# One subtraction of 2048 columns instead of two of 1024 for the rests of a weight stripe

**Profiler page.** The page is one execution under the profiler, slowest core; times in us unless marked ns, Lnnn a source line. Parts: engine busy times, 40 slices in busy tenths (PEclk is TensorE's granted clock), DMA queues, the critical chain, the costliest instruction groups (busy, mean ns, idle before and its releaser), DMA issues. The chain is left out here.

```text
span 4019.3 us, 70034 instructions
## 1 busy us (share of the span) xinstructions
PE 3858.8 (96%) x26200; PEld 3682.5 (92%) x26200; DVE 3058.9 (76%) x4100; ACT 1421.3 (35%) x2062; POOL 1526.2 (38%) x1285
## 2 busy tenths in 40 slices
PE   7999999999999896999999999999999999999997
PEld 7999988999999774989899999999999999999997
DVE  6875167777777433878679999999987888888887
ACT  5884122222222222223333333333333333333332
POOL 0000022333323122234215556656566555555551
PEclk9999999999999898999999999999999999999999
DMA  7988888999999897889679889888899999999996
GB/s 268 344 312 299 288 290 329 349 370 377 361 368 372 296 378 278 295 316 353 252 262 335 327 324 331 314 299 306 296 410 334 337 346 345 345 345 340 347 345 255
DMA packets 333939, 1310.11 MB, mean 326 GB/s; under 512 B 46800, under 2 KB 103280, under 8 KB 264192
## 3 DMA queue, kind: packets, MB, share of 16 engines
q1 hardware_dynamic: 201616, 646.09, 43.7%
q0 software_dynamic: 106800, 629.71, 42.6%
q10 hardware_dynamic: 25344, 31.99, 2.2%
HBM read 1237.86 MB, written 69.77 MB: 325 GB/s over the span
## 5 line engine op out<-in xcount | busy, mean ns | idle before, releaser
L130 PE MATMUL acc<-x_hi,w_hi 128*128 128x448 f32 x1296 | 476.7, 368 | 11.6 <-DVE w_lo L119 7.0
L114 ACT ACTIVATE w_hi<-w_raw 128x1024 fp32r<-128x1024 f32 x242 | 256.1, 1060 | 627.2 <-DMA w_raw<-in_w_gate 269.2
L130 PE MATMUL acc<-x_lo,w_hi 128*128 128x448 f32 x1296 | 474.6, 366 | 0.0
L130 PE MATMUL acc<-x_hi,w_lo 128*128 128x448 f32 x1296 | 474.5, 366 | 0.0
L2405 POOL DMA_INDIRECT routes_scratch<-gate_sums,route x320 | 381.0, 1191 | 149.2 <-issue 89.8
L119 DVE TENSOR_TENSOR w_lo<-w_raw,w_hi 128x1024 fp32r<-128x1024 f32 x242 | 295.3, 1222 | 164.2 <-ACT w_hi L114 163.4
L2816 POOL TENSOR_TENSOR tile_full<-act_and_gate 128x320 f32<-128x320 f32 x120 | 318.9, 2657 | 243.1 <-DVE tile_lo L2920 195.8
L2172 ACT ACTIVATE w_hi_a<-w_raw 128x1024 fp32r<-128x1024 f32 x270 | 278.8, 1057 | 290.7 <-PE acc L2990 244.2
L2190 PE MATMUL acc<-h_hi,w_hi_b 128*128 128x320 f32 (+1 forms) x1152 | 367.5, 319 | 14.5 <-DVE w_lo_b L2180 14.5
L2190 PE MATMUL acc<-h_hi,w_hi_a 128*128 128x320 f32 (+1 forms) x1152 | 367.6, 319 | 6.3 <-DVE w_lo_a L2180 5.6
L2190 PE MATMUL acc<-h_lo,w_hi_b 128*128 128x320 f32 (+1 forms) x1152 | 365.9, 318 | 0.0
(11 more groups left out here) (525 smaller groups left out, 10408.9 us busy)
## 6 DMA issues: line engine op xcount, KB each, us to landing
w_raw<-in_w_peer_u SPq DMA_DIRECT2D x256, 512.0 KB, 5.4
w_raw<-in_w_peer_v SPq DMA_DIRECT2D x256, 512.0 KB, 5.7
w_first<-in_w_gate SPq DMA_DIRECT2D x96, 512.0 KB, 4.8
w_raw<-in_w_gate SPq DMA_DIRECT2D x96, 512.0 KB, 7.1
w_first<-in_w_z SPq DMA_DIRECT2D x66, 512.0 KB, 5.2
w_raw<-in_w_z SPq DMA_DIRECT2D x66, 512.0 KB, 7.9
k_ring<-in_cache_k SPq DMA_DIRECT2D x64, 512.0 KB, 7.6
v_ring<-in_cache_v POOLq DMA_DIRECT2D x64, 512.0 KB, 8.6
```

Source lines behind the costliest of these rows:

```text
L114: nc.scalar.activation(w_hi[:, j % 4, :], raw[:, j % 4, :], ACT.Copy).then_inc(q["hi"], 1)
L130: last = nc.tensor.matmul(dst, l_, r_[:, cc, 0:cn], start=(cc == first and p_ == 0), stop=(cc == last_c and p_ == 2))
```

**Starting point.**

- median of 3 runs: 4005.16 us (4003.31 to 4030.86)
- the profiled execution: 4020.99 us, span 4019.3 us
- TensorE (PE) busy: 3858.8 us, 96%
- VectorE (DVE) busy: 3058.9 us, 76%
- ScalarE (ACT) busy: 1421.3 us, 35%
- GpSimd (POOL) busy: 1526.2 us, 38%
- rests of both tables and the queries: 542 records of 1024 columns, mean 1224 ns, 641.4 us
- queries and table u, table v: from about 1945 to 3200 us, and from there to 3990 us

**Computes.**

```python
q = (xt @ w_q).reshape(n, PEER_HEADS, 2, PEER_HALF)
s = jnp.einsum('nhpd,hpkd->nhpk', q, subkeys, preferred_element_type=F32)
s_top, i_top = lax.top_k(s, PEER_TOPK)
...
gate = jax.nn.softmax(best, axis=-1).astype(h.dtype)
...
a = jax.nn.gelu(jnp.einsum('ted,td->te', u[ib], xb), approximate=False)
return jnp.einsum('te,ted->td', gb * a, v[ib])
```

**Modification.** VectorE waits until ScalarE has rounded both halves of the stripe, subtracts both in one operation over 2 x 1024 columns, and then counts two half stripes at once. The first two halves of table v have code of their own and stay as they were.

```diff
         def split_lo(dve, i, s, q):
 
-            for h in range(2):
-                j = 2 * s + h
-                dve.wait_ge(q["hi"], 4 * i + j + 1)
-                hi, lo = slot(j)
-                nc.vector.tensor_tensor(lo, raw[:, j % 4, :], hi.bitcast(F32), ALU.subtract).then_inc(q["lo"], 1)
+            dve.wait_ge(q["hi"], 4 * i + 2 * s + 2)
+            k = s % 2
+            nc.vector.tensor_tensor(wide_lo[k][:], raw[:, 2 * k:2 * k + 2, :], wide_hi[k][:].bitcast(F32), ALU.subtract).then_inc(q["lo"], 2)
```

**Outcome.** The kernel now needs 0.86% more time.

The changed kernel takes 4046.50 us (median of 6 runs, 4040.43 to 4056.45); the kernel before, over the 6 runs measured with it, 4008.47 us. The ratio is 1.0086, with a 95% interval of 1.0069 to 1.0103: slower, by 38 us on the medians. The forecast was 4002 us, range 3993 to 4013. The two executions that were profiled lie closer together, 4049.1 against 4019.3 us of span: the one of the kernel before was 12.5 us above its median. So the traces can place some 30 us of the loss.

What follows compares the result with a forecast made beforehand. VectorE and TensorE were taken to limit in turn, VectorE full from about 2400 to 2900 us, TensorE the limit in table v. The sum was 4005 - 5 + 2 = 4002 us, 8 times in 10 between 3993 and 4013.

Steps and rivals of the forecast that it cites:

- What is saved: Every stripe's subtraction: one wide operation of about 2.28 us for two taking 2.35, saving 19 us of VectorE over 272 stripes.
- The 5 us that the full stretch of VectorE was to pass on: From about 2400 to 2900 us, VectorE full: some 70 stripes at 0.07 us saved each, 5 us off the kernel.
- TensorE has over 3 us to spare, so nothing is lost: Table v: the second rounding ends 0.5 us after VectorE begins now; TensorE works on the other stripe, so no cost.
- It stands 1.1 us longer, but once for each unbroken stretch, about 2 us in all: Where TensorE stands still for a first half: 1.1 us more per unbroken stretch, about 2 us with the queries' start.
- strongest way to the other side: VectorE catches up and falls behind with each head's lists; some 20 pauses cost 1.1 us each; kernel ends near 4020 us.
- base of 4005 us: Whole kernel: the starting time of the forecast sum, before 5 us saved and 2 us added.
- The stretch: About 2400 to 2900 us, where VectorE is full; the only part said to pass the saving on, 5 us.

**Why the prediction was wrong.**

The main cause: the change makes the rests of a stripe's first half ready 2.1 us later for TensorE, and between two stripes of table u there were only 3.6 us to spare. With both of its delays (VectorE waits for both rounded halves; both halves are counted together) and two operations of 1024 columns, so with everything of the change but its width, the kernel took 4042.62 us against 4009.18: 33.4 us slower (20 to 40 by the interval), of the 38.0 us that the whole change costs (4046.50 against 4008.47). The wait for both roundings alone cost 9.7 us, the common count alone 18.2.

- **What is saved was right, what it is worth was not.** The prediction put one wide subtraction at 2.28 us, where two took 2.35, and the saving at 19 us of VectorE. It measured 2.30 us, and the busy time of the subtractions fell from 641.4 to 622.3 us. The 5 us that the full stretch of VectorE was to pass on did not appear: from the 57th to the 121st stripe, which is from 2401 to 2905 us in the kernel before, the time grew from 503.6 to 511.5 us.

- **"TensorE has over 3 us to spare, so nothing is lost" was the step that failed.** It was read in table v, where ScalarE rounds each half as TensorE finishes the half four before, and the wait for the second rounding was then put at nothing for the whole change. For table v nothing in the times speaks against it: with the wide operation there alone the kernel took 4012.57 us against 4009.18, with 1.0 inside the interval of the ratio. In table u ScalarE first takes over a result, and rounds both halves only after it, one behind the other (2.01 us). There the wide rests end 1.53 us before TensorE wants them, at best, where the first half's had ended 3.6 us before.

- **"It stands 1.1 us longer, but once for each unbroken stretch, about 2 us in all" was the term that was mis-sized.** The first half comes 2.1 us later and not 1.1, and the reasoning holds for a VectorE that is behind all the time. It is not: each head brings stretches in which VectorE's work for a stripe takes up to 7.2 us, TensorE's 7.04, and others in which it catches up and waits for ScalarE. Before, the reserve of 3.6 us was used up and refilled, often without a pause. With 1.5 us TensorE paused more often: from the 5th to the 140th stripe it waited for rests 18 times, 29.9 us in all, instead of 8 times and 17.6 us, and the stretch grew from 1031.1 to 1051.3 us. The prediction named this course as its strongest way to the other side, with 20 pauses, but priced it at 15 us over its base of 4005 us; the change cost 38. Whether the two delays together cost more (33.4 us) than each alone (9.7 + 18.2 = 27.9) is not resolved: without the slowest of the four runs of both together, the median of the rest is 4038.55 us, 29.4 us slower.

- **The clock was not in the sum.** After some of its pauses TensorE's granted clock stood at the lower level, 1.2 GHz: 18 matmuls in 4 us at a mean of 0.57 where there are 29 at the full clock. Between the 5th and the 140th stripe that was 27 us instead of 17, which makes about 5 of the 20.2 us lost there, an estimate. So a pause can cost more than its own length.

- **The stretch was drawn too narrowly.** It counted 2400 to 2900 us, where VectorE's share is over 98%. But 11.7 of the 20.2 us were lost before it, 5.3 of them between the 5th and the 17th stripe, around 2010 to 2100 us, where VectorE was busy 84 of 100 us. A busy share of 84% over 100 us hides single stripes in which VectorE is the last to finish.

- **GpSimd was not in the sum.** Its DMA issues were held up for the length of a wide subtraction: scatters took 1349 ns on the mean against 1191, and the last gathered rows came late, so that VectorE waited 11.2 us for them. With two narrow operations the issues were back at 1205 ns and that wait at 1.0 us. But on the whole time this is not resolved: 4046.50 us with the wide operation and 4042.62 without it have overlapping intervals.

- **Later loads cost little.** With the load into a stripe's first slot put off until both halves are counted, and nothing else, the kernel took 4011.40 us against 4007.54, ratio 1.0018 (1.0004 to 1.0032).

**What to carry to other kernels.**

Merging two operations of a producer saves one fixed cost, here 0.05 to 0.07 us of 2.35. It delays the first result by the length of the second operation, here 1.1 us, and by the wait for the second input, here 1.0 us. So look up how much earlier than wanted that first result is now, in every stage that the shared helper serves, and not only in the one whose rows are at hand. Where two engines take turns in being the slower one, the time to spare is a buffer that is drained and refilled; a mean busy share does not show it, and a cut of it was paid for here in burst after burst. A merged operation can count only at its end, so it is best kept for places where the consumer wants nothing sooner.

**What the runs showed of the hardware.**

A GpSimd indirect DMA issue takes 0.96 to 0.98 us undisturbed. Of those up to 3080 us that met a VectorE subtraction of two SBUF operands, most ended 0.81 to 0.86 us after that operation did, and so took up to 3.1 us beside one of 2048 columns (issues that began in its first 0.3 us: 2.99 us in the middle) and up to 2.0 us beside one of 1024. The accumulation of gathered rows over 2048 columns, which reads two operands from SBUF as well, did the same: in the kernel before one ended at 2949.24, and the issue that had begun under it at 2947.49 ended at 2950.08. Beside the dot products of gathered rows, which read one operand from PSUM, the issues kept their 0.94 to 1.01 us.

Two operations of half the length let an issue in between them. In the kernel before (VectorE, then GpSimd):

```profile
2692.75 2.35 DVE L2180 TENSOR_TENSOR w_lo_b<-w_raw,w_hi_b 128x1024 fp32r<-128x1024 f32 x2
```

```profile
2692.91 1.92 POOL L2420 DMA_INDIRECT ring<-in_peer_u,eidx  x1 [0.31 <-issue]
```

The first of the two subtractions was over at 2693.97, and the issue ended 0.86 us later, at 2694.83, while the second ran until 2695.11.
